# Two layers of a hybrid mixer and mixture-of-experts block: expert slots in units of 32, a fused output projection and second norm, and expert weights on two queues

## The chip, the cores and the metric

The kernel runs on one core of a Trainium2 chip. The metric is the device time of one launch in microseconds. Three runs of the kernel before took 3148.7, 3151.72 and 3160.25 us; their median is 3151.72 us.

## What is computed

The program holds 768 tokens (512 latent tokens `x`, 256 context tokens `ctx`) of width 1024 in float32 and runs two layers over them. In the second layer only the latent tokens are carried to the output. The reference, cut to what matters here:

```python
def hybrid_layer(x, cx, ...):
    hx = modulate(rms_norm(x, norm1_g), mx[0], mx[1])
    ...                                                  # projections, two attentions, a convolution, a recurrence
    x = x + mx[2] * (jnp.concatenate([y_glob, y_conv, y_win, y_rec], axis=-1) @ w_out)
    tokens = modulate(rms_norm(x, norm2_g), mx[3], mx[4]).reshape(b * n, d)
    if with_ctx:                                         # layer 0 only
        ...
        tokens = jnp.concatenate([tokens, hc2], axis=0)
    f = moe_ffn(tokens, router_w, ...)
    x = x + mx[5] * f[:b * n].reshape(b, n, d)

def moe_ffn(h, ...):
    scores = sigmoid(h @ router_w)                       # 64 experts, 8 of them chosen for each token
    ...
    shared = (silu(h @ sh_gate) * (h @ sh_up)) @ sh_down
    return routed_experts(h, idx, w, w_gate, w_up, w_down) + shared

# for every expert e and every token t that chose it, summed into row t:
#   hid = silu(h[t] @ w_gate[e]) * (h[t] @ w_up[e]);  y = (hid @ w_down[e]) * weight(t, e)
```

`w_gate[e]` and `w_up[e]` are 1024 x 256, `w_down[e]` is 256 x 1024: 1 MiB each, so 3 MiB for each of 64 experts and 192 MiB in each layer. Layer 0 routes 768 x 8 = 6144 token rows of 4096 bytes, layer 1 routes 512 x 8 = 4096.

## The kernel before

Every stage is a block of five instruction streams (`stage`, L159 is the branch into and out of it) with a barrier behind it. A layer is: first norm, projections, attention, convolution, recurrence, output projection, second norm, routing with the shared expert, routed experts, and the sum of the experts' results (`combine`). `tiles_out(layer)` is the number of 128-token tiles that are carried on: 6 in layer 0, 4 in layer 1.

**Output projection** (`out_projection`, L1473 and on). SyncE loads `w_out` in two halves of 512 columns (`load_w_out`). TensorE goes through all tiles of the first half and then all of the second, 8 matmuls of 128x512 for each (L1487). VectorE multiplies each result by the gate row and adds it to `x` (`gated_add`, L1437 and L1438).

**Second norm** (`norm_rows`, called with kind 3 from `moe`). TensorE spreads four modulation rows over the partitions (`broadcast_row`, L337), ScalarE squares and sums each tile (L408), then there is one square root for all tiles (L410), then VectorE scales and shifts tile by tile (L441, L442), TensorE transposes (L399), ScalarE copies the transposed tile out of PSUM (L414), and SyncE stores the rows to HBM as `h_rows` (L380).

**Routing** (`route_and_share`). It computes the choice of experts, sorts the experts by the number of their tokens, and writes the list of experts by position (`expert`), so that position 0 is the expert with most tokens.

**Routed experts** (`routed_experts`, L1848 and on). The work is a fixed list of blocks of 128 slots, made at build time by `block_plan`. A table gives each position a capacity in halves of 64 slots: `HALVES`. A position with an even number of halves has whole blocks; two odd halves of two positions share one block. Layer 0 has 66 blocks (11 of them shared), layer 1 has 47 (19 shared); the last block of each, that of position `last_whole`, runs in a loop at the end (`more`), which would also take the tokens beyond a capacity. For block b:

- VectorE compares slot numbers with ranks (`find`, L2015 and L2021), TensorE turns this into token numbers and weights (`slots_of`, L2155), and VectorE writes the index columns (`place_in`). This runs three blocks ahead (`SEEK`).
- GpSimd gathers the 128 rows from `h_rows` (L1954), TensorE transposes them (`turn`, L2166) and ScalarE copies them to `rowsT` (L2103).
- TensorE multiplies by the gate and up weights (`gate_up`): 8 matmuls of 512 columns, L2186, for a whole block. In a shared block each of the 8 steps is two matmuls with 64 weight columns, one for each expert, that write the partitions 0 to 63 and 64 to 127 of one PSUM tile (L2181). float32 matmuls show as two records each.
- ScalarE and VectorE make the hidden values (L2118, L2086, L2090), TensorE transposes them (L2196), ScalarE copies (L2125), and TensorE multiplies by the down weights (`down`, L2215 or L2211).
- ScalarE scales the result (L2112, in `finish`) and GpSimd adds it to `expert_sums` in HBM by an indirect DMA with addition (L1965); each of these waits until the one before has landed. Slots without a token go to spare rows, so this transfer always has 128 rows, while a gather skips them.

TensorE's order in an iteration is: `gate_up(b)`, `turn(b+1)`, `slots_of(b+3)`, `down(b-1)`, `turn_hidden(b)`. There are four buffers of expert weights (`NW = 4`, tiles `moe_w_gu`, `moe_w_down`, `ex_w_gu`, `ex_w_down`). The first two experts are loaded in the routing stage. SyncE loads the others in the order of their first use:

```python
for n in range(2, N_EXP - 1):
    if n >= NW:
        sp.wait_ge(gu_done, last_use[n - NW] + 1)
    load_gate_up(sp, A, layer, r, ORDER[n], w_gu[n % NW], gu_in[n % NW])
    if n >= NW:
        sp.wait_ge(y_done, last_use[n - NW] + 1)
    load_down(sp, A, layer, r, ORDER[n], w_down[n % NW], dn_in[n % NW])
```

So 61 experts of a layer are loaded in this stage ahead of the closing loop, two before it and one in the loop.

## Time and profile before

| | |
|---|---|
| median of three runs | 3151.72 us |
| profiled execution: time | 3149.4 us |
| profiled execution: span | 3147.6 us |
| TensorE, VectorE, ScalarE, GpSimd busy | 83%, 38%, 23%, 18% |
| weight loads and other plain DMAs (q1) | 529.56 MB, 44.3% of 16 engines |
| indirect DMAs (q0) | 101.22 MB, 13.6% of 16 engines |
| mean granted clock | 0.894 |

Places in the span, in us from its start: output projection of layer 0 at 641 to 739, its second norm to 768, routing to 884, routed experts to 1716; in layer 1 output projection at 2231 to 2302, second norm to 2323, routing to 2405, routed experts to 3120.

A row of the trace names the line, the engine, the operation, the tile written and the tiles read (`out<-in`), the shape and a count. "Idle before" is the time the engine stood still just before, with what ended it. PE is TensorE's matmul side, PEld its weight loads, DVE VectorE, ACT ScalarE, POOL GpSimd, SPq the queue of SyncE.

### The profile page before, as it was taken

What the parts mean: (1) busy time and instruction counts of PE and PEld (TensorE: products, weight loads), DVE (VectorE), ACT (ScalarE), POOL (GpSimd) and SP (SyncE); (2) the same over time, 40 slices, a digit from 0 to 9 for tenths busy, and PEclk for the clock granted to TensorE, in tenths of its full rate; (3) what the DMA queues carried; (4) which work ended last, traced back from release to release, by engine and by line L of the source; (5) the groups of instructions that cost most, each with busy time, mean ns of one, the idle gap of its engine ahead of it and who ended that gap; (6) DMA issues with size and microseconds to landing.
All of it is one profiled execution on the core that took longest, in us unless ns stands there. A gap on an engine that the chain in (4) does not pass through costs nothing. (4 is left out here: it accounts for less than half of the span.)

```text
span 3147.6 us, 32375 instructions
## 1 busy us (share of the span) xinstructions
PE 2617.4 (83%) x11060; PEld 1449.5 (46%) x11061; DVE 1185.0 (38%) x2575; ACT 716.1 (23%) x1103; POOL 561.0 (18%) x348
## 2 busy tenths in 40 slices
PE   5999857687979999999995699866776888888884
PEld 2587534434534444454443368534443333444332
DVE  3557669523432222222222467567233111111112
ACT  2123642201012222222221222633010121111110
POOL 0023006100012222222221005024000121121110
PEclk7999978787989999999998799977777998999997
DMA  5110015223158889999995211033234799999994
GB/s 202 51 44 27 1 51 187 88 54 120 65 210 283 269 263 375 368 376 354 362 360 174 73 54 41 1 103 116 54 144 177 266 375 372 367 369 362 365 363 153
DMA packets 194087, 632.84 MB, mean 201 GB/s; under 512 B 40821, under 2 KB 104821, under 8 KB 143113
## 3 DMA queue, kind: packets, MB, share of 16 engines
q1 hardware_dynamic: 161098, 529.56, 44.3%
q0 software_dynamic: 32832, 101.22, 13.6%
q8 instruction: 94, 1.54, 0.2%
q14 instruction: 63, 0.52, 0.0%
HBM read 569.89 MB, written 79.17 MB: 206 GB/s over the span
## 5 line engine op out<-in xcount | busy, mean ns | idle before, releaser
L2086 DVE TENSOR_TENSOR ex_sig<-ex_sig,ex_ps_g 128x256 f32<-128x256 f32 x111 | 46.8, 421 | 1074.0 <-ACT ex_sig L2118 1074.0
L2186 PE MATMUL ex_ps_g<-moe_w_gu,ex_rowsT 128*128 128x512 f32 x704 | 315.1, 601 | 5.4 <-DMA moe_w_gu<-in_exp_w_up 2.9
L1954 POOL DMA_INDIRECT ex_rows<-h_rows,ex_at_in x113 | 155.1, 1373 | 836.5 <-DVE ex_at_in L2043 805.5
L2186 PE MATMUL ex_ps_g<-ex_w_gu,ex_rowsT 128*128 128x512 f32 x592 | 260.2, 592 | 0.0
L537 PE MATMUL p_ps<-w_in_t,hT 128*128 128x256 f32 x1056 | 230.8, 380 | 3.7 <-PE p_ps L537 3.1
L1965 POOL DMA_INDIRECT expert_sums<-ex_res,ex_at_out x111 | 175.7, 1583 | 323.9 <-DMA expert_sums<-ex_res,ex_at_out 188.6
L2118 ACT ACTIVATE ex_sig<-ex_ps_g 128x256 f32<-128x256 f32 x111 | 42.7, 385 | 782.2 <-PE ex_ps_g L2186 479.7
L2181 PE MATMUL ex_ps_g<-moe_w_gu,ex_rowsT 128*64 128x512 f32 x496 | 174.5, 671 | 51.9 <-DMA ex_w_gu<-in_exp_w_up 33.0
L537 PEld LDWEIGHTS p_ps<-w_in_t,hT 128*128 128x128 f32 x1056 | 199.6, 190 | 35.2 <-issue 8.6
L2186 PEld LDWEIGHTS ex_ps_g<-moe_w_gu,ex_rowsT 128*128 128x128 f32 x704 | 132.7, 194 | 157.2 <-issue 153.6
L2181 PE MATMUL ex_ps_g<-ex_w_gu,ex_rowsT 128*64 128x512 f32 x464 | 166.7, 672 | 37.8 <-DMA ex_w_gu<-in_exp_w_up 21.0
L539 PE MATMUL p_ps<-hT,w_in_t 128*128 128x512 f32 (+1 forms) x544 | 189.6, 509 | 5.7 <-PEq L166 3.7
L2112 ACT ACTIVATE ex_res<-ex_ps_y,ex_wt 128x1024 f32<-128x1024 f32 x111 | 123.7, 1114 | 299.6 <-PE ex_ps_y L2215 215.6
L2186 PEld LDWEIGHTS ex_ps_g<-ex_w_gu,ex_rowsT 128*128 128x128 f32 x592 | 109.9, 191 | 123.9 <-issue 123.9
L2215 PE MATMUL ex_ps_y<-moe_w_down,ex_hid 128*128 128x512 f32 x352 | 161.7, 602 | 0.0
L1487 PE MATMUL out_ps<-w_out_t,yT 128*128 128x512 f32 x320 | 143.4, 612 | 15.6 <-DMA w_out_t<-in_w_out 15.6
L2103 ACT ACTIVATE ex_rowsT<-ex_ps_x 128x1024 f32<-128x1024 f32 x111 | 113.7, 1024 | 160.2 <-PE ex_ps_x L2166 160.2
L539 PEld LDWEIGHTS p_ps<-hT,w_in_t 128*128 128x128 f32 x544 | 103.2, 191 | 91.6 <-issue 86.2
L2166 PEld LDWEIGHTS ex_ps_x<-cst,ex_rows 128*128 128x128 f32 x888 | 114.0, 190 | 67.6 <-issue 62.3
L2215 PE MATMUL ex_ps_y<-ex_w_down,ex_hid 128*128 128x512 f32 x296 | 136.1, 602 | 2.3 <-ACT ex_hid L2125 2.3
L2166 PE MATMUL ex_ps_x<-cst,ex_rows 128*128 128x128 f32 x888 | 121.0, 280 | 5.2 <-DMA ex_rows<-h_rows,ex_at_in 5.2
L1317 PE MATMUL rec_ps_s<-rec_qe,rec_ke 128*128 128x128 f32 x560 | 94.3, 329 | 32.0 <-DVE p_feat L1216 27.7
(367 smaller groups left out, 3606.3 us busy)
## 6 DMA issues: line engine op xcount, KB each, us to landing
moe_w_gu<-in_exp_w_gate SPq DMA_DIRECT2D x64, 1024.0 KB, 13.1
moe_w_gu<-in_exp_w_up SPq DMA_DIRECT2D x64, 1024.0 KB, 18.2
moe_w_down<-in_exp_w_down SPq DMA_DIRECT2D x64, 1024.0 KB, 13.6
ex_w_gu<-in_exp_w_gate SPq DMA_DIRECT2D x64, 1024.0 KB, 12.1
ex_w_gu<-in_exp_w_up SPq DMA_DIRECT2D x64, 1024.0 KB, 16.1
ex_w_down<-in_exp_w_down SPq DMA_DIRECT2D x64, 1024.0 KB, 15.6
rec_w_mod<-in_w_mod SPq DMA_DIRECT2D x80, 512.0 KB, 4.8
w_in_t<-in_w_in SPq DMA_DIRECT2D x22, 1024.0 KB, 5.5
```

The costliest lines, as they stand in the source:

```text
L537: last = nc.tensor.matmul(ps[:, n % 8, 0:width], hT[:, k, t0:t0 + P], w[:, c % 2, k, :], start=(k == 0), stop=(k == KT - 1))
L539: last = nc.tensor.matmul(ps[:, n % 8, 0:width], w[:, c % 2, k, col:col + P], hT[:, k, t0:t0 + width], start=(k == 0), stop=(k == KT - 1))
L1317: last = nc.tensor.matmul(ps_s[:, m % 2, gg, n * P:(n + 1) * P], ke[:, lev % 2, i, gg, :], qe[:, lev % 2, G * i + gg, :, :].rearrange("p h ...
L1487: last = nc.tensor.matmul(ps[:, n % 4, :], yT[:, k, i * P:(i + 1) * P], w[:, h, k, :], start=(k == 0), stop=(k == KT - 1))
L1954: pool.indirect_dma_start(out=rows[:, b % 2, :], out_offset=None, in_=h_dram[:, :], in_offset=bass.IndirectOffsetOnAxis(ap=at_in[:, b, :], ...
L1965: pool.indirect_dma_start(out=y_dram[:, :], out_offset=bass.IndirectOffsetOnAxis(ap=at_out[:, b, :], axis=0), in_=res[:, b % 2, :], in_off ...
L2103: nc.scalar.activation(rowsT[:, :], ps_x[:, :], ACT.Copy).then_inc(rowsT_done, 1)
L2112: nc.scalar.activation(res[:, b % 2, :], ps_y[:, :], ACT.Copy, scale=wt[:, b, :]).then_inc(res_done, 1)
L2166: last = nc.tensor.transpose(ps_x[:, k * P:(k + 1) * P], every(rows[:, b % 2, :], KT, k), ident)
L2181: last = nc.tensor.matmul(ps_g[h * HALF:(h + 1) * HALF, 0:2 * HID], rowsT[:, k * P + h * HALF:k * P + (h + 1) * HALF], w_gu[n % NW][:, :, ...
L2186: last = nc.tensor.matmul(ps_g[:, 0:2 * HID], rowsT[:, k * P:(k + 1) * P], w[:, :, k, :], start=(k == 0), stop=(k == KT - 1))
L2215: last = nc.tensor.matmul(ps_y[:, h * BANK:(h + 1) * BANK], hid[:, b % 2, m * P:(m + 1) * P], w_down[load_of[b][0] % NW][:, m, h * BANK:(h ...
```

## The change

1. Capacities are counted in quarters of 32 slots (`QUARTERS`). A block now holds one piece of 4 quarters or two pieces of two positions: 3+1, 2+2 or 1+3 quarters. `block_plan` builds groups by remainders and interleaves them so that the number of new experts keeps pace with the number of blocks. Layer 0 has 57 blocks and layer 1 has 40, the closing one included.
2. A piece of 96 columns is issued as a matmul with 64 columns and one with 32 (`column_tiles`), so a 3+1 block has three matmuls in each step: 64, 32 and 32 columns.
3. `out_projection` and the second `norm_rows` are one stage, `out_and_norm`, which goes tile by tile; the square root is taken for each tile. `w_out` lies in the space of `p_tok`; one tile `rowsT` serves as both norms' output and the mixers' output, and later holds the fourth expert buffer.
4. SyncE issues the gate weights only. ScalarE issues the up weights behind its sigmoid and the down weights in `finish`.

The number of blocks by pieces, worked out from the two plans (without the closing block of each layer):

| | whole | two matmuls a step | three matmuls a step | new experts a block |
|---|---|---|---|---|
| layer 0 before | 54 | 11 | 0 | 0 or 1, and 2 in a block of two new ones |
| layer 0 after | 28 | 11 | 17 | 0 to 2, mostly 1 |
| layer 1 before | 27 | 19 | 0 | 1 or 2, once 0 |
| layer 1 after | 10 | 17 | 12 | 1 or 2 |

```diff
-HALVES = ((5,) + (3,) * 11 + (2,) * 42 + (1,) * 10, (3,) * 2 + (2,) * 26 + (1,) * 36)
+QUARTERS = ((9,) + (6,) * 3 + (5,) * 8 + (4,) * 16 + (3,) * 25 + (2,) * 11, (5,) * 2 + (4,) * 9 + (3,) * 15 + (2,) * 31 + (1,) * 7)
...
+    for p in rest[1]:
+        t = rest[3].pop(0)
+        groups.append(whole(t, p) + [((t, base(t), 3), (p, base(p), 1))])
+    while len(rest[3]) >= 4:
+        a, b, c, d = [rest[3].pop(0) for _ in range(4)]
+        groups.append(whole(a, b, c, d) + [((a, base(a), 3), (b, base(b), 1)), ((b, base(b) + 1, 2), (c, base(c), 2)), ((d, base(d), 3), (c, base(c) + 2, 1))])
...
+    while groups:
+        group = min(groups, key=lambda g: abs((n + loads(g)) * all_blocks - (len(plan) + len(g)) * all_loads))
...
+def column_tiles(c, n):
+    return [(c, n)] if n in (QUART, 2 * QUART, P) else [(c, 2 * QUART), (c + 2 * QUART, n - 2 * QUART)]
...
@@ gate_up
+                    for k in range(KT):
+                        for n, (_, _, c, size) in zip(load_of[b], spans(PLAN[b])):
+                            for at, cols in column_tiles(c, size):
+                                last = nc.tensor.matmul(ps_g[at:at + cols, 0:2 * HID], rowsT[:, k * P + at:k * P + at + cols],
                                                         w_gu[n % NW][:, :, k, :], start=(k == 0), stop=(k == KT - 1))
...
@@ SyncE, routed experts
-                    load_gate_up(sp, A, layer, r, ORDER[n], w_gu[n % NW], gu_in[n % NW])
-                    if n >= NW:
-                        sp.wait_ge(y_done, last_use[n - NW] + 1)
-                    load_down(sp, A, layer, r, ORDER[n], w_down[n % NW], dn_in[n % NW])
+                    load_gate_up(sp, A, layer, r, ORDER[n], w_gu[n % NW], gu_in[n % NW], (0,))
...
@@ ScalarE, finish(b)
                     act.wait_ge(y_done, b + 1)
+                    for n in range(NW, N_EXP - 1):
+                        if last_use[n - NW] == b:
+                            load_down(act, A, layer, r, ORDER[n], w_down[n % NW], dn_in[n % NW])
...
@@ ScalarE, main loop
+                for n in range(2, NW):
+                    load_gate_up(act, A, layer, r, ORDER[n], w_gu[n % NW], gu_in[n % NW], (1,))
+                    load_down(act, A, layer, r, ORDER[n], w_down[n % NW], dn_in[n % NW])
...
                     nc.scalar.activation(sig[:, :], ps_g[:, 0:HID], ACT.Sigmoid).then_inc(sig_done, 1)
+                    for n in range(NW, N_EXP - 1):
+                        if last_use[n - NW] == b:
+                            load_gate_up(act, A, layer, r, ORDER[n], w_gu[n % NW], gu_in[n % NW], (1,))
...
@@ out_and_norm, TensorE
+                spread_rows(0, 2)
+                for n, (i, h) in enumerate(jobs):
...
+                    if i == 0:
+                        spread_rows(2 * n + 2, 2 * n + 4)
+                    elif h:
+                        turn(i - 1)
+                turn(tiles - 1)
...
@@ out_and_norm, VectorE, for each tile i
+                    for h in range(2):
...
+                        gated_add(nc.vector, o, g, gate, ps[:, n % 4, :], i, h, tmp[:, :]).then_inc(added, 1)
+                    dve.wait_ge(squared, i + 1)
+                    nc.vector.tensor_scalar(rs[:, i:i + 1], ss[:, i:i + 1], 1.0 / D, EPS, ALU.mult, ALU.add).then_inc(varied, 1)
+                    dve.wait_ge(rooted, i + 1)
+                    o.then(nc.vector.reciprocal(rs[:, i:i + 1], rs[:, i:i + 1]))
...
```

The order of instructions at three places. First TensorE around the output projection and second norm of layer 0, before (the matmuls into `out_ps` are the projection, those into `row_ps_0` the spread rows, those into `hT_ps_0` the transposes) and after (`on_ps` the projection, `on_ps_t` spread rows and transposes in turn):

```order
L1475 UNCONDITIONAL_BRANCH
L337 MATMUL out_ps_row<-mods,cst 128x512 x4
L1487 MATMUL out_ps<-w_out_t,yT 128x512 x96
L159 UNCONDITIONAL_BRANCH
L385 UNCONDITIONAL_BRANCH
L337 MATMUL row_ps_0<-mods,cst 128x512 x8
L399 MATMUL hT_ps_0<-cst,h_tok_0 128x128 x48
```

```order
L1518 UNCONDITIONAL_BRANCH
L358 MATMUL on_ps_t<-mods,cst 128x512 x4
L1547 MATMUL on_ps<-p_tok,rowsT 128x512 x8
L358 MATMUL on_ps_t<-mods,cst 128x512 x4
L1547 MATMUL on_ps<-p_tok,rowsT 128x512 x8
L358 MATMUL on_ps_t<-mods,cst 128x512 x4
L1547 MATMUL on_ps<-p_tok,rowsT 128x512 x16
L1535 MATMUL on_ps_t<-cst,on_h_tok 128x128 x8
L1547 MATMUL on_ps<-p_tok,rowsT 128x512 x16
L1535 MATMUL on_ps_t<-cst,on_h_tok 128x128 x8
```

The transposes of a tile now stand behind the projection of the next tile, and only the last tile's are left behind the last projection.

Second, TensorE at the first shared block of layer 0, before and after (each row is one step of `gate_up` or part of it; the first number of a shape is the number of weight columns):

```order
L2215 MATMUL ex_ps_y<-moe_w_down_0,ex_hid 128x512 x4
L2196 MATMUL ex_ps_h<-cst,ex_mixed 128x128 x2
L2181 MATMUL ex_ps_g<-moe_w_gu_0,ex_rowsT 64x512 x16
L2166 MATMUL ex_ps_x<-cst,ex_rows 128x128 x8
```

```order
L2314 MATMUL ex_ps_y<-moe_w_down_0,ex_hid 128x512 x4
L2299 MATMUL ex_ps_h<-cst,ex_mixed 128x128 x2
L2288 MATMUL ex_ps_g<-ex_w_gu_0,ex_rowsT 64x512
L2288 MATMUL ex_ps_g<-ex_w_gu_0,ex_rowsT 32x512
L2288 MATMUL ex_ps_g<-rowsT,ex_rowsT 32x512
L2288 MATMUL ex_ps_g<-ex_w_gu_0,ex_rowsT 64x512
L2288 MATMUL ex_ps_g<-ex_w_gu_0,ex_rowsT 32x512
L2288 MATMUL ex_ps_g<-rowsT,ex_rowsT 32x512
```

Within a step the width of the weights now changes from 64 to 32 columns and back; before, it changed only between steps of different kinds. The three pieces of a step write the partitions 0 to 63, 64 to 95 and 96 to 127.

Third, ScalarE in one iteration of the experts' loop of layer 0, before and after:

```order
L2118 ACTIVATE ex_sig<-ex_ps_g 128x256
L2103 ACTIVATE ex_rowsT<-ex_ps_x 128x1024
L2112 ACTIVATE ex_res<-ex_ps_y,ex_wt 128x1024
L2125 ACTIVATE ex_hid<-ex_ps_h 128x256
```

```order
L2223 ACTIVATE ex_sig<-ex_ps_g 128x256
L1947 TENSOR_LOAD moe_expert
L1953 ISA
L1953 DMA moe_w_gu_0<-in_exp_w_up 128x2048
L2202 ACTIVATE ex_rowsT<-ex_ps_x 128x1024
L1959 ISA
L1959 DMA moe_w_down_0<-in_exp_w_down 128x2048
L2214 ACTIVATE ex_res<-ex_ps_y,ex_wt 128x1024
L2233 ACTIVATE ex_hid<-ex_ps_h 128x256
```

Two DMA issues, each behind the reading of an expert's number, stand between ScalarE's four operations; each comes ahead of a copy that others wait for.

## Rows read from the trace of the kernel before

**Rows 1.** Busy time of each engine in stretches of the experts' stages.
```profile
core 0: us, PE busy (x) PEld busy (x) DVE busy (x) ACT busy (x) POOL busy (x), PEclk, DMA share, GB/s
893.00:901.00 8.00, 2.70 (x14) 2.20 (x14) 3.30 (x13) 0.00 (x0) 1.54 (x1) 0.50 1.01 425
902.00:1676.00 774.00, 762.15 (x2892) 371.64 (x2893) 171.52 (x652) 178.18 (x256) 195.87 (x127) 0.99 0.92 319
1200.00:1600.00 400.00, 394.85 (x1456) 196.46 (x1453) 91.52 (x346) 94.23 (x135) 105.18 (x67) 1.00 1.02 364
2423.00:3080.00 657.00, 574.89 (x2234) 260.13 (x2234) 111.80 (x476) 125.19 (x180) 123.10 (x89) 0.92 0.95 345
2480.00:3050.00 570.00, 492.63 (x1916) 223.14 (x1911) 97.88 (x417) 108.02 (x156) 108.50 (x78) 0.92 1.01 368
2430.00:2478.00 48.00, 47.57 (x200) 21.67 (x199) 10.29 (x44) 10.16 (x15) 9.42 (x7) 1.00 0.48 140
```

**Rows 2.** Longest waits in layer 1's experts, 2480 to 3080: us, times, longest.
```profile
PE ex_ps_g L2181 <- DMA ex_w_gu<-in_exp_w_up: 48.4, 9, 13.7
```

**Rows 3.** TensorE in order of time, one whole and one shared block: start us, us.
```profile
1000.70 7.03 PE L2186 MATMUL ex_ps_g<-ex_w_gu,ex_rowsT 128*128 128x512 f32 x16
1007.57 1.04 PE L2166 MATMUL ex_ps_x<-cst,ex_rows 128*128 128x128 f32 x8
...
1012.59 7.03 PE L2186 MATMUL ex_ps_g<-ex_w_gu,ex_rowsT 128*128 128x512 f32 x16
...
1024.33 7.09 PE L2181 MATMUL ex_ps_g<-ex_w_gu,ex_rowsT 128*64 128x512 f32 x32
1031.35 1.15 PE L2166 MATMUL ex_ps_x<-cst,ex_rows 128*128 128x128 f32 x8
...
1036.50 1.02 PE L2186 MATMUL ex_ps_g<-moe_w_gu,ex_rowsT 128*128 128x512 f32 x2
```

**Rows 4.** Scatters, lines of 1200 to 1600 and 2480 to 3050; the page's indirect queue.
```profile
L1965 POOL DMA_INDIRECT expert_sums<-ex_res,ex_at_out x33 | 52.3, 1585 | 86.2 <-DMA expert_sums<-ex_res,ex_at_out 71.7 <-ACT ex_res L2112 8.2 <-issue 6.3
L1965 POOL DMA_INDIRECT expert_sums<-ex_res,ex_at_out x39 | 61.7, 1582 | 100.7 <-ACT ex_res L2112 47.3 <-DMA expert_sums<-ex_res,ex_at_out 46.6 <-issue 6.8
q0 software_dynamic: 32832, 101.22, 13.6%
```

**Rows 5.** TensorE in the prologue: two steps of four matmuls of 32-partition columns.
```profile
17.18 1.90 PE L292 MATMUL mod_ps<-w_mod_t,cT 128*2 128x512 f32 x16 [1.28 <-DMA w_mod_t<-in_w_mod]
```

**Rows 6.** Weight loads of the transposes behind a whole and behind a shared block.
```profile
1007.14 0.19 PEld L2166 LDWEIGHTS ex_ps_x<-cst,ex_rows 128*128 128x128 f32 x1 [0.24 <-issue]
...
1031.35 0.95 PEld L2166 LDWEIGHTS ex_ps_x<-cst,ex_rows 128*128 128x128 f32 x8 [0.81 <-issue]
```

**Rows 7.** End of the output projection and second norm, layer 0, then layer 1.
```profile
737.62 0.69 DVE L1437 TENSOR_TENSOR out_tmp<-out_ps,out_gate 128x512 f32<-128x512 f32 x1 [5.45 <-PE out_ps L1487]
740.04 1.06 ACT L408 ACTIVATE h_sq<-x_res 128x1024 f32<-128x1024 f32 x1 [93.65 <-PEq L166]
744.54 3.78 PE L337 MATMUL row_ps<-mods,cst 2*128 2x512 f32 x8 [0.97 <-DVE mul_row L424]
749.51 0.16 DVE L430 TENSOR_SCALAR h_rstd<-h_ss 128x6 f32<-128x6 f32 x1
750.17 1.28 DVE L441 SCALAR_TENSOR_TENSOR h_tok<-x_res,h_rstd,mul_row 128x1024 f32<-128x1024 f32 x1
751.49 1.23 DVE L442 TENSOR_TENSOR h_tok<-h_tok,add_row 128x1024 f32<-128x1024 f32 x1
752.77 1.97 PE L399 MATMUL hT_ps<-cst,h_tok 128*128 128x128 f32 x8 [4.45 <-DVE h_tok L442]
...
767.45 1.02 ACT L414 ACTIVATE h2T<-hT_ps 128x1024 f32<-128x1024 f32 x1 [1.09 <-PE hT_ps L399]
...
2300.62 0.69 DVE L1437 TENSOR_TENSOR out_tmp<-out_ps,out_gate 128x512 f32<-128x512 f32 x1 [5.45 <-PE out_ps L1487]
...
2321.76 1.02 ACT L414 ACTIVATE h2T<-hT_ps 128x1024 f32<-128x1024 f32 x1 [1.43 <-PE hT_ps L399]
```

**Rows 8.** ScalarE's copy of the transposed rows, and a DMA issue.
```profile
1008.64 1.02 ACT L2103 ACTIVATE ex_rowsT<-ex_ps_x 128x1024 f32<-128x1024 f32 x1 [0.49 <-PE ex_ps_x L2166]
1014.18 0.34 SPq L1840 DMA_DIRECT2D moe_w_gu<-in_exp_w_gate  x1
```

More of the change, by code:

```diff
@@ L99, in block_plan, with spans @@
         plan += group
-        while n_light * len(heavy) < len(light) * (i + 1):
-            plan += light[n_light]
-            n_light += 1
-    return plan
+        n += loads(group)
+    return plan
+def spans(block):
+    return [(pos, at, sum(piece[2] for piece in block[:n]) * QUART, size * QUART) for n, (pos, at, size) in enumerate(block)]
+def column_tiles(c, n):
+    return [(c, n)] if n in (QUART, 2 * QUART, P) else [(c, 2 * QUART), (c + 2 * QUART, n - 2 * QUART)]
 def shape_constants():
@@ L215, in build @@
                 g["cum"] = sb(f"log_gate_sums{layer}", [P, 2, NT, 2, P + 1], stack=mix)
[L216 to L219 removed]
+                with nc.sbuf_tensor(f"w_in_t{layer}", [P, 2, KT, CW], F32) as w:
+                    norm_rows(nc, A, g, layer, 0, "norm1_g", g["rowsT"], None, NT, w)
+                    projections(nc, A, g, layer, g["rowsT"], w)
+                g["yT"] = g["rowsT"]
                 attention(nc, A, g, layer)
@@ L1826, in first_uses @@
     for block in block_plan(layer):
-        for pos, _ in block:
+        for pos, *_ in block:
             if pos not in order:
@@ L1859, in routed_experts @@
     NB, SEEK, NW = len(PLAN), 3, 4
-    PLAN.append(((last_whole(layer), 0), (last_whole(layer), 1)))
+    PLAN.append(((last_whole(layer), 0, 4),))
     NF = NB + 1
     W_MORE = (N_EXP - 1) % NW
-    shared = [pos[0] != pos[1] for pos in ([half[0] for half in block] for block in PLAN)]
-    load_of = [[ORDER.index(pos) for pos in dict.fromkeys(half[0] for half in block)] for block in PLAN]
+    load_of = [[ORDER.index(piece[0]) for piece in block] for block in PLAN]
     last_use = [max(b for b in range(NF) if n in load_of[b]) for n in range(N_EXP)]
@@ L2028, in place_in @@
                     dve.wait_ge(slots, b + 1)
-                    if shared[b]:
-                        for h in range(2):
-                            last = v.tensor_copy(slot[h * HALF:(h + 1) * HALF, b, :], ps_i[h * HALF:(h + 1) * HALF, h * N_VALS:(h + 1) * N_VALS])
-                    else:
-                        last = v.tensor_copy(slot[:, b, :], ps_i[:, 0:N_VALS])
+                    for h, (_, _, c, n) in enumerate(spans(PLAN[b])):
+                        last = v.tensor_copy(slot[c:c + n, b, :], ps_i[c:c + n, h * N_VALS:(h + 1) * N_VALS])
                     last.then_inc(copied, 1)
@@ L2151, in slots_of @@
                         pe.wait_ge(copied, b)
-                    for h in range(2 if shared[b] else 1):
-                        e = expert_at(pe, r, PLAN[b][h][0])
+                    for h, (pos, *_) in enumerate(PLAN[b]):
+                        e = expert_at(pe, r, pos)
                         for i in range(tiles):
```

202 lines of the change are left out of this document (124 added, 78 removed).

## The prediction

> **What bounds the kernel now.** I read the busy table first, stage by stage, because the page's 83% for TensorE is a mean over stages with different limits; then the waits, then TensorE in order of time. In layer 0's experts TensorE never stops: busy 762.15 of 774.00 us for 65 blocks, 11.9 us a block, while the DMA share is 0.92 over the whole and full (1.02) from 1200 to 1600 [rows 1]. So layer 0 is at TensorE's limit with the DMA engines close behind. In layer 1 it is the other way: from 2480 to 3050 the DMA share is 1.01, TensorE is busy 492.63 of 570.00, and its long stops end with weights landing, 13.7 us the longest [rows 1, 2]. Layer 1 is at the DMA limit, except that from 2430 to 2478 the DMA engines are half idle (0.48) [rows 1]: the first blocks use experts 0 and 1 again, so no buffer comes free until the third block. Around the second norm TensorE mostly waits for VectorE: 30 us in layer 0, 22 in layer 1 [rows 7].
>
> **Blocks, TensorE's side.** A whole block takes 1012.59 - 1000.70 = 11.89 us from one `gate_up` to the next, one that holds a shared `gate_up` 1036.50 - 1024.33 = 12.17 [rows 3]. Layer 0 goes from 65 to 56 blocks: 28 x 11.9 + 28 x 12.2 = 675 us instead of 774. That takes a step of 64, 32 and 32 columns to cost what a step of 64 and 64 costs. No row shows this mix. The nearest rows: two 64-column pieces on separate columns run at once, 7.02 us to the next step's start against 6.87 for one whole piece [rows 3]; and four pieces on separate columns run at once, 16 records of 512 columns in 1.90 us, where one after the other at 0.43 each they would take 6.9 [rows 5]. The lower bound is therefore 0 more than a two-piece block (nothing excludes a small gain, but the stream of 512 columns sets the step). The upper bound is that the change of width makes the 64-column piece and the 32-column pieces take turns. I take the lower one: all rows with pieces on separate columns show them together. The rows in which a new width waits for the old one, the weight load that stands 0.81 us instead of 0.24 [rows 6], use the same columns, and so can't tell the one reason from the other. The Trainium skill speaks against it (TensorEngine Tiling (Array Packing), Key Properties): a change of tiling mode, unlike a change of tile, drains TensorE. By that rule each step would cost twice. It is the first rival below.
>
> **Blocks, the DMA side.** Nearly pure weight loads run at 425 GB/s [rows 1]. From 1200 to 1600 364 x 0.4 = 145.6 MB moved. In it are 33 scatters of 0.524 MB [rows 4], 17.3 MB; the other 128.3 MB at 425 take 302 us, which leaves 98 / 33 = 3.0 us a scatter. From 2480 to 3050 209.8 MB moved with 39 scatters [rows 1, 4], and the same sum gives 3.2. (The indirect queue's 101.22 MB are 113 scatters and the 10240 routed rows, so a gather costs by tokens, not by blocks [rows 4].) I take 3.1 us for a scatter; its bytes alone at 425 would be 1.2, the other bound. Layer 0 after: 61 experts x 3.146 MB + 25.2 MB of gathers = 217 MB, 511 us, + 56 x 3.1 = 684 us. It can start at 885 and pauses some 4 us until the first block frees a buffer, so the last weights land near 1573. TensorE's 675 us from 902 end at 1577, plus 3 for the first block at the lower clock. Two limits this close with only four buffers between them don't overlap perfectly; I add 12 us and get 1592 where 1676 stood: **-84 us** (between -70 and -99).
>
> Layer 1 after: 191.9 + 16.8 MB = 208.7 MB, 491 us, + 39 x 3.1 = 612, against 634 before, so -22. The half-idle start, 48 x 0.52 = 25 us [rows 1], shrinks to about 8, since expert 0 is done after block 0 and one new expert in two has its buffer at once: -17. For lumps (two new experts in a block, four buffers) I give back 4: **-35 us** (-18 to -45).
>
> **Output projection and norm.** Layer 0: from the last projection matmul (737.6) to the last copy's end (768.5) is 30.9 us [rows 7]. After the change only the last tile's chain is left: gated add 1.4, square and sum 1.25, scale, root and reciprocal 750.17 - 749.51 = 0.66, two VectorE steps 2.55, transposes 1.97, copy 1.02, links 0.2: 9.1 us. Saved 21.8. Into TensorE's stream come five transposes at some 1.0 (1.04 in [rows 3]) and four spreads that stood in the norm, 3.78 us for eight records at the lower clock [rows 7], so 5 + 5 us, and a barrier of 0.7 goes: **-13**. The chain of one tile, 6 us, hides under the 13.7 us of the next tile's two projections; TensorE's wait for it is nil. Layer 1: 22.2 - 9.1 saved, three transposes and one spread added, 4.5 us, barrier 0.7: **-9**. The second half of `w_out` is needed one job earlier than before, that is 6.9 us [rows 3], which bounds what it can cost in a layer; before, no job waited for it, so I take 0. The route stage and all others stay; table loads of ScalarE are as many as before.
>
> **Queues.** ScalarE's issues cost 0.34 us each [rows 8] plus the reading of the expert's number, some 0.9 together. Behind the sigmoid this delays the copy of transposed rows, which now ends at 1009.66, while `gate_up` starts at 1012.59 [rows 3, 8]: 2.9 us of cover. In `finish` it delays the scaled result, needed a block later. So 0 on the path; without the cover it would be at most 0.9 x 95 blocks = 86 us. At its start ScalarE has four issues ahead of the first copy, some 4 us, while the first gather is still on its way. The gain in DMA rate is 0: the engines are full already.
>
> **Sum.** -84 - 35 - 13 - 9 = -141 us on the profiled execution's 3149.4 us gives **3008 us**. That execution stands 2.3 us below the median of the three runs, which I leave.
>
> **Rivals.** *The widths take turns* (slower). Each of the 8 steps of `gate_up` and 4 of `down` would take two turns of 2 x 0.43 us with a tail of 0.15 each (7.02 - 6.87), 2.0 us instead of 0.88: 12 x 1.13 = 13.6 us a three-piece block. Layer 0 has 17: +231, so TensorE needs 675 + 231 = 906 instead of 774, +132 us, with the DMA engines waiting. Layer 1 has 12, eight of them in its first 13 blocks: those take 13 x 12.1 + 109 = 266 us, the rest is bound by 41 loads at 7.4 + 26 gathers and scatters at 4.1, 410 us, together 676 + 3 against 657: +20. With the -22 of the norm that is +130: **3280 us** (3240 to 3310). For it: [rows 6], and the Trainium skill's rule above. Against it: [rows 5], and that every width change seen shares columns. It decides as soon as a turn costs over a third of the full doubling. If the pieces run together but a change of width costs its tail of 0.15 twice a step, it is 3.6 us a block, +60 in layer 0 only: 3068.
>
> *The scatters become the chain.* GpSimd already waits 71.7 us in 33 scatters for the one before to land, at 12 us a block [rows 4]. With three queues of work on the same engines a scatter gets a smaller share and may land later. If its period grows from 12 to 13.5 us, layer 0 needs 56 x 13.5 = 756 instead of 690: **3075 us**. The Trainium skill's rule for this (DMA: Bandwidth & Descriptors, Queues, rings and completion order): each engine takes the rings that have work in turn. Against it: SyncE's and ScalarE's loads stop when buffers are full, which gives the share back.
>
> *It does not do what it says:* a capacity is too small on the chip. Running the reference's routing gives sorted counts that all fit, the tightest 160 of 160 and 32 of 32 in layer 1. One token over costs one more pass of the closing loop, some 20 us: 3030.
>
> **Chances.** Forecast 0.55, turns 0.31, tails 0.05, scatters 0.07, an extra pass 0.02. The forecast's own range is 2980 to 3045. The likeliest one is 3008. To leave out no more than 2 in 10 the range must reach into the turns: 2980 to 3285 leaves out 0.05 below and 0.14 above. A measurement of this kernel tells 0.5%, 16 us, from no change: faster 0.65, same 0.04 (turns that cost a third), slower 0.31.
>
> **What would show it.** The busy table of layer 0's experts should have TensorE and the DMA engines both full and end some 84 us sooner; layer 1's a DMA share near 1 from the first 10 us. TensorE in order of time decides between forecast and first rival: a three-piece `gate_up` takes 7.1 us (right) or about 16 (wrong). Between the last projection and the route stage there should be 9 to 10 us. GpSimd's wait for its own scatters should stay near 2 us each; 4 or more means the second rival. The forecast is wrong if three-piece steps exceed 1.2 us, or if the copies of ScalarE turn up among TensorE's waits.

## The result, and the profile after

3290.4 us (median of 4 runs, 3285.7 to 3297.9) against 3154.2 (4 runs, 3148.7 to 3160.3): **slower by 4.3%**, ratio 1.0434, interval [1.0405, 1.0462]. The profiled execution took 3297.9 us, span 3295.7. This is the first rival, worked out at 3280, and not the forecast of 3008; it lies 5 us above the top of the stated range, 3285.

The experts' stages after, in the view of [rows 1]: busy time of each engine, the clock, the DMA share and GB/s. Each stretch runs from the first to the last sigmoid of a layer's blocks, which marks the same place in every kernel below.

```profile
core 0: us, PE busy (x) PEld busy (x) DVE busy (x) ACT busy (x) POOL busy (x), PEclk, DMA share, GB/s
910.00:1794.00 884.00, 883.38 (x3415) 309.25 (x3415) 153.16 (x594) 152.82 (x220) 162.92 (x108) 1.00 0.79 270
2555.00:3222.00 667.00, 619.25 (x2476) 206.05 (x2478) 98.39 (x423) 105.57 (x152) 101.46 (x74) 0.97 0.90 331
```

In layer 0 TensorE is busy 883 of 884 us while the DMA share fell to 0.79: fewer blocks and fewer bytes, and yet longer. In layer 1 it is busy 619 of 667 us. So the time is in what TensorE does. Here are its rows in order of time: a three-piece `gate_up`, the start of a two-piece one, and a three-piece `down`. Each matmul of 512 columns shows as two records; in the rows `128*64 ... x3` the first two records are those of the 64-column tile and the third is that of a 32-column tile; the last row, where the view ends, has the 64-column tile's two alone.

```profile
start us, us, engine line op out<-in xcount [idle before <-releaser]
924.56 1.62 PE L2288 MATMUL ex_ps_g<-ex_w_gu,ex_rowsT 128*64 128x512 f32 x3
925.57 0.62 PE L2288 MATMUL ex_ps_g<-rowsT,ex_rowsT 128*32 128x512 f32 x1
926.02 0.59 PE L2288 MATMUL ex_ps_g<-ex_w_gu,ex_rowsT 128*32 128x512 f32 x1
926.03 0.59 PE L2288 MATMUL ex_ps_g<-rowsT,ex_rowsT 128*32 128x512 f32 x1
926.55 1.62 PE L2288 MATMUL ex_ps_g<-ex_w_gu,ex_rowsT 128*64 128x512 f32 x3
...
940.45 0.82 PE L2274 MATMUL ex_ps_x<-cst,ex_rows 128*128 128x128 f32 x5
...
945.43 0.64 PE L2288 MATMUL ex_ps_g<-rowsT,ex_rowsT 128*64 128x512 f32 x1
945.43 0.64 PE L2288 MATMUL ex_ps_g<-moe_w_gu,ex_rowsT 128*64 128x512 f32 x1
945.91 0.59 PE L2288 MATMUL ex_ps_g<-rowsT,ex_rowsT 128*64 128x512 f32 x1
945.91 0.59 PE L2288 MATMUL ex_ps_g<-moe_w_gu,ex_rowsT 128*64 128x512 f32 x1
...
991.20 8.01 PE L2314 MATMUL ex_ps_y<-moe_w_down,ex_hid 128*64 128x512 f32 x24
...
1011.48 1.07 PE L2288 MATMUL ex_ps_g<-rowsT,ex_rowsT 128*64 128x512 f32 x2
```

Read the start times. Two tiles of 64 start together (945.43, 945.43). The two tiles of 32 also start together (926.02, 926.03). But 64 and 32 never do: a step starts at 924.56 with the 64-column tile, whose two records take 1.07 us; its 32-column tiles follow at 925.57, as those end; and the next step starts at 926.55. A step is 1.99 us, the `gate_up` 940.45 - 924.56 = **15.89 us** where the two-piece one takes 7.02, and the `down` 8.0 where it takes 3.65. That is 8.87 + 4.36 = 13.2 us a block; the rival said 13.6. The weight load of the first 32-column tile of a step (925.57) has stood 0.81 us, the same wait as at the width change in [rows 6].

The output projection's end in layer 0, which answers to [rows 7]:

```profile
start us, us, engine line op out<-in xcount [idle before <-releaser]
749.70 4.88 PE L1547 MATMUL on_ps<-p_tok,rowsT 128*128 128x512 f32 x11
...
754.62 0.69 DVE L1458 TENSOR_TENSOR on_tmp<-on_ps,on_gate 128x512 f32<-128x512 f32 x1 [5.45 <-PE on_ps L1547]
...
760.48 1.97 PE L1535 MATMUL on_ps_t<-cst,on_h_tok 128*128 128x128 f32 x8 [5.00 <-DVE on_h_tok L1618]
762.49 1.02 ACT L1560 ACTIVATE rowsT<-on_ps_t 128x1024 f32<-128x1024 f32 x1 [3.93 <-PE on_ps_t L1535]
764.25 0.33 SPq L1691 DMA_DIRECT2D rt_w<-in_router_w  x1
```

From the last projection (754.6) to the last copy's end (763.5) is 8.9 us; 9.1 was predicted. The fused stage starts at 649.9, so it takes 114.4 us where the two stages took 769.3 - 641.6 = 127.7: -13.3. In layer 1 it is 82.7 for 91.8: -9.1. Both terms stand.

Where the difference of the two spans lies, from the first (F) and last (L) sigmoid of each layer:

| | before | after | |
|---|---|---|---|
| start to F of layer 0 | 911.7 | 910.4 | -1.3 |
| layer 0, F to L | 764.6 | 883.5 | **+118.9** |
| L of layer 0 to F of layer 1 | 757.1 | 761.1 | +4.0 |
| layer 1, F to L | 646.8 | 666.6 | **+19.8** |
| L of layer 1 to the end | 67.4 | 74.1 | +6.7 |
| span | 3147.6 | 3295.7 | +148.1 |

The third row hides two costs beside the fusion's -9. The first block of layer 1 is a three-piece one, and its `gate_up` lies ahead of the first sigmoid. It takes 2554.90 - 2537.57 = 17.3 us, where before a whole one took 2433.24 - 2423.39 = 9.9: +7.5, the turns again. (Both begin at the lower clock: 0.55 and 0.50 were granted in their first 4 us.) The closing loop of layer 0 starts 4.6 us later after the last sigmoid (see the last part).

```profile
2537.57 17.39 PE L2288 MATMUL ex_ps_g<-moe_w_gu,ex_rowsT 128*64 128x512 f32 x48 [1.11 <-ACT ex_rowsT L2202]
2554.90 1.16 PE L2274 MATMUL ex_ps_x<-cst,ex_rows 128*128 128x128 f32 x8
```

The first row hides the fusion's -13: the recurrence, which nothing touched, ended 8.3 us later in this execution. The nine profiles of kernels with the fused stage reach F of layer 0 between 898.5 and 910.4, the three without between 911.7 and 915.9, so such a row scatters by some 10 us and is no finding.

### The profile page after: what moved, and what is told of

Read it like the earlier page. It is cut to its first block and busy times, and to the rows that moved or that the text cites. A ratio compares the mean times of both kernels' runs of the same rounds, so it can differ in the third digit from the quotient of the medians.

```text
span 3295.7 us, 34405 instructions
## 1 busy us (share of the span) xinstructions
PE 2806.6 (85%) x11920; PEld 1339.0 (41%) x11921; DVE 1157.8 (35%) x2489; ACT 672.3 (20%) x1047; POOL 507.9 (15%) x316
## 5 line engine op out<-in xcount | busy, mean ns | idle before, releaser
L2288 PE MATMUL ex_ps_g<-moe_w_gu,ex_rowsT 128*64 128x512 f32 (+2 forms) x1456 | 621.4, 610 | 11.6 <-DMA moe_w_gu<-in_exp_w_gate 5.9
L2288 PE MATMUL ex_ps_g<-rowsT,ex_rowsT 128*64 128x512 f32 (+2 forms) x736 | 352.3, 609 | 16.3 <-DMA moe_w_gu<-in_exp_w_gate 16.3
L2288 PE MATMUL ex_ps_g<-ex_w_gu,ex_rowsT 128*64 128x512 f32 (+2 forms) x704 | 334.3, 605 | 5.7 <-DMA rowsT<-in_exp_w_gate 5.7
L2314 PE MATMUL ex_ps_y<-moe_w_down,ex_hid 128*64 128x512 f32 (+2 forms) x728 | 313.6, 607 | 6.5 <-DMA ex_w_down<-in_exp_w_down 4.0
L2288 PEld LDWEIGHTS ex_ps_g<-moe_w_gu,ex_rowsT 128*64 128x64 f32 (+2 forms) x1456 | 156.2, 139 | 302.1 <-issue 295.1
L558 PE MATMUL p_ps<-w_in_t,rowsT 128*128 128x256 f32 x1056 | 230.8, 380 | 3.7 <-PE p_ps L558 3.1
L558 PEld LDWEIGHTS p_ps<-w_in_t,rowsT 128*128 128x128 f32 x1056 | 199.6, 190 | 35.2 <-issue 8.6
L560 PE MATMUL p_ps<-rowsT,w_in_t 128*128 128x512 f32 (+1 forms) x544 | 191.9, 513 | 5.8 <-PEq L186 3.7
L2314 PE MATMUL ex_ps_y<-rowsT,ex_hid 128*64 128x512 f32 (+2 forms) x368 | 179.0, 611 | 11.9 <-DMA moe_w_down<-in_exp_w_down 11.8
L2314 PE MATMUL ex_ps_y<-ex_w_down,ex_hid 128*64 128x512 f32 (+2 forms) x352 | 169.2, 605 | 0.2 <-issue 0.2
## 6 DMA issues: line engine op xcount, KB each, us to landing
ex_w_gu<-in_exp_w_gate SPq DMA_DIRECT2D x32, 1024.0 KB, 13.1
ex_w_gu<-in_exp_w_up ACTq DMA_DIRECT2D x32, 1024.0 KB, 12.2
```

What stands on the lines that cost most here:

```text
L558: last = nc.tensor.matmul(ps[:, n % 8, 0:width], hT[:, k, t0:t0 + P], w[:, c % 2, k, :], start=(k == 0), stop=(k == KT - 1))
L560: last = nc.tensor.matmul(ps[:, n % 8, 0:width], w[:, c % 2, k, col:col + P], hT[:, k, t0:t0 + width], start=(k == 0), stop=(k == KT - 1))
L2288: last = nc.tensor.matmul(ps_g[at:at + cols, 0:2 * HID], rowsT[:, k * P + at:k * P + at + cols], w_gu[n % NW][:, :, k, :], start=(k == 0), ...
L2314: last = nc.tensor.matmul(ps_y[at:at + cols, h * BANK:(h + 1) * BANK], hid[:, b % 2, m * P + at:m * P + at + cols], w_down[n % NW][:, m, h ...
```

## Experiments

Lengths of the experts' stages (F to L) of all kernels, from one profile each, with the medians of their runs and the ratio to the kernel before on the same chip (its medians there were 3151 to 3155 us). The profile of e_halves, at 3077.6 us, is 15 us below the median of its runs, so its two lengths are short by some part of that.

| kernel | us | ratio, interval | layer 0 | layer 1 |
|---|---|---|---|---|
| before | | | 764.6 | 646.8 |
| the change | 3290.4 | 1.0434 [1.0405, 1.0462] | 883.5 | 666.6 |
| e_all32 | 2990.4 | 0.9469 [0.9444, 0.9493] | 680.4 | 584.6 |
| e_grouped | 3210.0 | 1.0180 [1.0150, 1.0209] | 837.9 | 636.8 |
| e_halves | 3092.6 | 0.9808 [0.9783, 0.9834] | 750.6 | 610.1 |
| e_all32_1q | 3140.9 | 0.9961 [0.9945, 0.9977] | 695.4 | 713.5 |
| e_1q_late | 2983.7 | 0.9453 [0.9429, 0.9476] | 663.6 | 591.2 |
| e_down_act | 2982.4 | 0.9454 [0.9435, 0.9473] | 666.6 | 586.5 |
| e_halves_1q | 3127.6 | 0.9916 [0.9895, 0.9937] | 756.6 | 648.5 |
| e_unfused | 3017.2 | 0.9568 [0.9547, 0.9589] | 686.1 | 585.9 |
| e_before_late | 3122.3 | 0.9907 [0.9888, 0.9926] | 756.5 | 630.1 |
| e_one_queue | 3445.5 | 1.0933 [1.0909, 1.0957] | 907.9 | 803.0 |

### Is it the mix of widths?

**e_all32.** A block with an odd piece uses tiles of 32 columns alone.

```diff
-def column_tiles(c, n):
-    return [(c, n)] if n in (QUART, 2 * QUART, P) else [(c, 2 * QUART), (c + 2 * QUART, n - 2 * QUART)]
+def tiles_of(load_of, block):
+    pieces = [(n, c, size) for n, (_, _, c, size) in zip(load_of, spans(block))]
+    width = QUART if any(size // QUART % 2 for _, _, size in pieces) else 2 * QUART
+    return [(n, at, min(size, width) if size < P else P) for n, c, size in pieces for at in ([c] if size == P else range(c, c + size, width))]
...
+                        for n, at, cols in tiles_of(load_of[b], PLAN[b]):
```

> A block that holds an odd piece uses tiles of 32 columns only, four a step (a three-quarter piece as 32, 32, 32), so that no block mixes 32 and 64 columns; all else as in the change. Theory (unequal widths take turns, equal widths run side by side): its gate_up goes from 15.89 us to 7.1, its down from 8.0 to 3.6, layer 0's experts from 911 us to about 700, and the whole from 3290 to between 3005 and 3045 (the forecast of 3008 and the 8 us by which the stages before the projection ended late). Rival A (it is not the mix, a tile of 32 columns is slow beside any other): four of them a step are no faster than one after the other in pairs, 1.7 us a step or more, gate_up 13.8 us or more, the whole 3240 or more. Rival B (the records themselves, 33% more weight loads and matmuls to issue): gate_up between 8 and 10 us, the whole 3060 to 3110.

**e_grouped.** The same tiles as the change, but the loop over k runs inside the width, in `gate_up` and likewise in `down`.

```diff
+def width_runs(load_of, block):
+    tiles = [(n, at, cols) for n, (_, _, c, size) in zip(load_of, spans(block)) for at, cols in column_tiles(c, size)]
+    return [[t for t in tiles if t[2] == width] for width in sorted({t[2] for t in tiles}, reverse=True)]
...
-                    for k in range(KT):
-                        for n, (_, _, c, size) in zip(load_of[b], spans(PLAN[b])):
-                            for at, cols in column_tiles(c, size):
+                    for run in width_runs(load_of[b], PLAN[b]):
+                        for k in range(KT):
+                            for n, at, cols in run:
...
```

> The same tiles of 64, 32 and 32 columns, but all steps of the 64-column tile first and then all steps of the two 32-column ones, so that the width changes once or twice in a gate_up and not sixteen times. Theory (turns, each 2 x 0.43 us, and 0.13 us at each of the two changes in a step of 1.98 us): the two turns stay, 8 x 1.72 = 13.8 us a gate_up and 6.9 a down, 3.0 us a block less than now; 17 blocks of layer 0 give -51 us, the 12 of layer 1 little, so 3230 to 3250. Rival (the widths can run together, and each change costs 0.55 us): without the changes gate_up takes 7 to 8 us, and the whole falls to about 3020.

TensorE in order of time in the same block, first of e_all32, then of e_grouped:

```profile
start us, us, engine line op out<-in xcount [idle before <-releaser]
923.25 0.63 PE L2289 MATMUL ex_ps_g<-ex_w_gu,ex_rowsT 128*32 128x512 f32 x3
...
923.71 0.60 PE L2289 MATMUL ex_ps_g<-ex_w_gu,ex_rowsT 128*32 128x512 f32 x3
...
924.13 0.60 PE L2289 MATMUL ex_ps_g<-ex_w_gu,ex_rowsT 128*32 128x512 f32 x3
...
930.26 1.16 PE L2276 MATMUL ex_ps_x<-cst,ex_rows 128*128 128x128 f32 x8
```

```profile
start us, us, engine line op out<-in xcount [idle before <-releaser]
913.79 7.63 PE L2294 MATMUL ex_ps_g<-ex_w_gu,ex_rowsT 128*64 128x512 f32 x17
...
926.84 0.59 PE L2294 MATMUL ex_ps_g<-ex_w_gu,ex_rowsT 128*32 128x512 f32 x1
926.84 0.59 PE L2294 MATMUL ex_ps_g<-rowsT,ex_rowsT 128*32 128x512 f32 x1
927.27 0.59 PE L2294 MATMUL ex_ps_g<-ex_w_gu,ex_rowsT 128*32 128x512 f32 x1
927.27 0.59 PE L2294 MATMUL ex_ps_g<-rowsT,ex_rowsT 128*32 128x512 f32 x1
927.80 1.16 PE L2280 MATMUL ex_ps_x<-cst,ex_rows 128*128 128x128 f32 x8
```

e_all32's block does the same work with more instructions, four matmuls a step, and its `gate_up` takes 930.26 - 923.25 = **7.01 us**. Records of 32 columns come every 0.43 us, four at a time. So neither a narrow tile nor the number of records costs anything here: the mix does, and the whole falls to 2990 us, 9% below the change and 15 us below the expected range. Rivals A and B are out.

e_grouped changes the width twice in a `gate_up` and not sixteen times, and it takes 927.80 - 913.79 = **14.01 us**: one turn of 7.0 for the 64-column tile and one of 7.0 for the two of 32. The price of the change splits: 7.0 us, the larger part, is work of the two widths one after the other, and 15.89 - 14.01 = 1.9 us for 14 changes fewer, 0.13 each, is the changing itself. The rival (0.55 a change, and overlap without them) expected 7 to 8 us and did not come, but this run is no clean test of it: here the 32-column tiles are issued behind all eight steps of the 64-column tile, and no run has equal widths in that order to show that they would still overlap. That the two widths don't run side by side rests on the change's own rows, where every 32-column tile starts as the 64-column tile's records end, and on e_all32. The whole came to 3210, lower than the 3230 to 3250 expected: layer 0 gave -46 of the expected -51, but layer 1, where I expected little, gave -30; why so much is open.

### What did the queues do?

**e_halves.** Fusion, planner and two queues kept, but slots in units of 64.

```diff
-QUARTERS = ((9,) + (6,) * 3 + (5,) * 8 + (4,) * 16 + (3,) * 25 + (2,) * 11, (5,) * 2 + (4,) * 9 + (3,) * 15 + (2,) * 31 + (1,) * 7)
+HALVES = ((5,) + (3,) * 11 + (2,) * 42 + (1,) * 10, (3,) * 2 + (2,) * 26 + (1,) * 36)
+QUARTERS = tuple(tuple(2 * n for n in layer) for layer in HALVES)
...
+    odd = [p for p in range(N_EXP) if size[p] % 4]
+    pairs = list(zip(odd[0::2], odd[1::2]))
+    groups = [whole(p, q) + [((p, base(p), 2), (q, base(q), 2))] for p, q in pairs]
```

> The change without its quarter units: slots come in units of 64 with the capacities of the kernel before (65 and 46 blocks and the closing one), planned by the change's rule of loads against blocks; output projection fused with the second norm and the queues' split stay. Theory: the fusion's -22 us and nothing from the queues in layer 0, up to -10 in layer 1's start (first loads stand in two queues, and blocks alternate new and old experts from the first): 3115 to 3140. Rival (the split of the queues costs the experts, by ScalarE's reading of expert numbers or by slower scatters): 3150 or more, and the stage of layer 0's experts longer than its 787 us.

**e_all32_1q.** e_all32 with one queue, as before.

```diff
-                    load_gate_up(sp, A, layer, r, ORDER[n], w_gu[n % NW], gu_in[n % NW], (0,))
+                    load_gate_up(sp, A, layer, r, ORDER[n], w_gu[n % NW], gu_in[n % NW])
+                    if n >= NW:
+                        sp.wait_ge(y_done, last_use[n - NW] + 1)
+                    load_down(sp, A, layer, r, ORDER[n], w_down[n % NW], dn_in[n % NW])
...
-                for n in range(2, NW):
-                    load_gate_up(act, A, layer, r, ORDER[n], w_gu[n % NW], gu_in[n % NW], (1,))
-                    load_down(act, A, layer, r, ORDER[n], w_down[n % NW], dn_in[n % NW])
...
```

> As the kernel with 32-column tiles only in blocks with an odd piece, but all expert weights on SyncE's queue again, in the order of the kernel before. Theory (the engines that move the data are the limit, not the queue; ScalarE's issues are hidden): within 10 us of it either way. Rival (with one queue a down load that waits for its buffer holds back the next gate and up loads, which costs where blocks bring one or two new experts in turn): 20 us or more slower. Other rival (ScalarE's issues delay its copies): faster by 10 to 60 us.

The theory missed both. e_halves came to 3093, 22 us below the range, and one queue cost e_all32 **150 us**, 129 of it in layer 1. The theory that a split of queues is worth nothing, because the engines that move the data are full, fell with it: on one queue they are not full. What came is the rival put on record for e_all32_1q, a down load that holds back the next gate and up loads. Layer 1 of e_all32_1q: its stretch, then TensorE's waits, then those of SyncE's queue (us in total, times, longest):

```profile
2346.00:3060.00 714.00, 504.88 (x2754) 207.50 (x2748) 98.46 (x423) 105.06 (x151) 101.25 (x74) 0.85 0.87 310
```

```profile
PE ex_ps_g L2284 <- DMA moe_w_gu<-in_exp_w_up: 124.1, 16, 15.5
PE ex_ps_g L2284 <- DMA ex_w_gu<-in_exp_w_up: 74.0, 10, 15.6
```

```profile
SPq L1949 <- PE ex_ps_y L2309: 509.0, 35, 25.7
SPq L1949 <- PE ex_ps_g L2284: 39.7, 3, 22.4
```

TensorE waits for up weights. SyncE's queue stands, 509 us in 35 waits, for `ex_ps_y`, the `down` product whose end frees a *down* buffer. In the code that wait sits between two experts' loads, and since `down(b-1)` is issued behind `gate_up(b)`, it ends a block later than the wait for the gate and up buffer. The loads behind it in the queue stand as long, though the gate and up buffer they need is mostly free by then: SyncE's queue waits for one only 3 times, 39.7 us. Two readings are left: the order in the queue, or the number of queues. Three kernels tell them apart.

**e_1q_late.** e_all32_1q with each down load one place later.

```diff
+            def down_of(sp, n):
+                if n >= NW:
+                    sp.wait_ge(y_done, last_use[n - NW] + 1)
+                load_down(sp, A, layer, r, ORDER[n], w_down[n % NW], dn_in[n % NW])
...
                     load_gate_up(sp, A, layer, r, ORDER[n], w_gu[n % NW], gu_in[n % NW])
-                    if n >= NW:
-                        sp.wait_ge(y_done, last_use[n - NW] + 1)
-                    load_down(sp, A, layer, r, ORDER[n], w_down[n % NW], dn_in[n % NW])
+                    if n > 2:
+                        down_of(sp, n - 1)
+                down_of(sp, N_EXP - 2)
```

> 32-column tiles only in blocks with an odd piece, and all expert weights on SyncE's queue, but the down load of an expert is issued behind the gate and up loads of the next one. Theory (head of the line: on one queue a down load that waits for its buffer, two products after the gate and up buffer is free, holds the next gate and up loads back; that made 3141 of 2990): most of the loss comes back, 2990 to 3040, and TensorE's waits of 195 us for up weights in layer 1 fall below 110. Rival (two queues move more at once than one, 383 GB/s against 326 in layer 1): it stays at 3110 to 3150.

**e_down_act.** SyncE loads gate and up, ScalarE the down weights alone.

```diff
-                    load_gate_up(sp, A, layer, r, ORDER[n], w_gu[n % NW], gu_in[n % NW], (0,))
+                    load_gate_up(sp, A, layer, r, ORDER[n], w_gu[n % NW], gu_in[n % NW])
...
-                    load_gate_up(act, A, layer, r, ORDER[n], w_gu[n % NW], gu_in[n % NW], (1,))
...
```

> 32-column tiles only in blocks with an odd piece; gate and up weights on SyncE's queue, down weights alone on ScalarE's. Theory (only the down load's wait must leave SyncE's queue): the same as with up and down on ScalarE's, 2975 to 3005. Rival (the gain is that gate and up travel on two queues at once): 3050 or more. Other rival (ScalarE's issues cost something where experts change often): 2950 to 2975.

**e_before_late.** The kernel before with e_1q_late's edit alone.

```diff
...
-                    if n >= NW:
-                        sp.wait_ge(y_done, last_use[n - NW] + 1)
-                    load_down(sp, A, layer, r, ORDER[n], w_down[n % NW], dn_in[n % NW])
+                    if n > 2:
+                        down_of(sp, n - 1)
+                down_of(sp, N_EXP - 2)
```

> The kernel before with one edit: the down load of an expert is issued behind the gate and up loads of the next one, still all on SyncE's queue. Theory (its layer 1 too loses time at the head of that queue: 35 us is what two queues gave the units-of-64 kernel, 3093 against 3128): 3110 to 3130, all of it in layer 1's experts. Rival (in units of 64 the gain of two queues came from the first blocks' loads standing in two queues, which one queue does not give): 3145 to 3160.

One queue in the other order gives 2984 us, as good as two (2990): 157 us from moving an instruction. Layer 1 of e_1q_late, the same views:

```profile
2318.00:2909.00 591.00, 493.95 (x2744) 203.92 (x2746) 98.37 (x423) 105.07 (x151) 101.24 (x74) 0.92 1.01 376
```

```profile
PE ex_ps_g L2289 <- DMA moe_w_gu<-in_exp_w_up: 59.9, 14, 10.5
PE ex_ps_g L2289 <- DMA ex_w_gu<-in_exp_w_up: 29.3, 7, 8.4
```

```profile
SPq L1949 <- PE ex_ps_y L2314: 308.9, 35, 20.9
```

The DMA share is 1.01 again on one queue, 376 GB/s as with two (377 in e_all32), and the two waits for up weights halve. So a second queue by itself is worth nothing, and the place of one wait in a queue is worth 713.5 - 591.2 = 122 us in layer 1. SyncE's queue still stands 309 us in 35 waits for `ex_ps_y` there: what counts is not how long a queue stands, but which loads stand behind. By the Trainium skill (Perfetto Trace Analysis, DMA Instruction — HWDGE (DVE, Sync)) the issuing sequencer itself waits for the semaphores ahead of a DMA, and turns to its next instruction only when it is done with this one. The trace agrees: the 509 us above are such waits, and the next expert's gate and up loads stood behind each. e_before_late shows the same in the kernel before: one edit, 3122 us, -29 (17 in layer 1, 8 in layer 0, where I expected none).

**e_halves_1q.** e_halves with one queue in the order of before, by e_all32_1q's edit.

```diff
-                    load_gate_up(sp, A, layer, r, ORDER[n], w_gu[n % NW], gu_in[n % NW], (0,))
+                    load_gate_up(sp, A, layer, r, ORDER[n], w_gu[n % NW], gu_in[n % NW])
...
+                    load_down(sp, A, layer, r, ORDER[n], w_down[n % NW], dn_in[n % NW])
```

> Units of 64, fused projection and norm, the change's planner, all expert weights on SyncE's queue: beside the kernel before, only the fusion and the order of blocks are new. Theory (fusion -22, and of the 62 us by which the units-of-64 kernel with two queues was faster, the rest came from the queues): 3125 to 3140. Rival (the order of blocks gave the rest, by its start with a shared block): 3090 to 3110.

3128 us: 35 more than with two queues, which the profiles place in layer 1 (648.5 against 610.1), and 25 less than before, which leaves some 3 us for the order of blocks beside the fusion's 22.

**e_one_queue.** The change, with its mixed widths, on one queue in the order of before.

```diff
-                    load_gate_up(sp, A, layer, r, ORDER[n], w_gu[n % NW], gu_in[n % NW], (0,))
+                    load_gate_up(sp, A, layer, r, ORDER[n], w_gu[n % NW], gu_in[n % NW])
...
+                    load_down(sp, A, layer, r, ORDER[n], w_down[n % NW], dn_in[n % NW])
```

> The change with its tiles of 64, 32 and 32 columns, but all expert weights on SyncE's queue in the order of before. Theory (in layer 0 TensorE's turns are the limit and the queue costs little; in layer 1 the head of the line costs about what it costs with 32-column tiles, 129 us, less what the turns hide, some 20 to 60): 3340 to 3400. Rival (turns and queue hide each other, since neither TensorE nor the data engines are full): within 20 us of 3290.

3446 us, 155 more than the change and above my range. I had taken the turns to hide part of the hold. In the sum they hide none of it: layer 1 has 803 us where the change has 667, 136 more, and with equal widths one queue cost 129. SyncE's queue stands 575 us for `ex_ps_y` in layer 1 where it stood 509. That fits a `down` buffer's wait that ends a block later, where a three-piece block takes TensorE 12.2 + 13.2 = 25.4 us; no run isolates it.

### The fusion by itself

**e_unfused.** e_all32 with the output projection and the second norm as in the kernel before.

```diff
-                out_and_norm(nc, A, g, layer, h_dram)
+                out_projection(nc, A, g, layer)
...
+        norm_rows(nc, A, g, layer, 3, "norm2_g", g["rowsT"], h_dram, tiles_out(layer))
         route_and_share(nc, A, g, layer, g["rowsT"], gate, y_dram, r)
```

> 32-column tiles only in blocks with an odd piece, two queues, but the output projection and the second norm as two stages, as in the kernel before. Theory (fusion is worth 13 in layer 0 and 9 in layer 1): 22 us slower than the fused one, 3005 to 3020. Rival (the second norm's stage let layer 1's weights and the clock recover, so that fusion gives back part): within 8 us of 2990.

27 us slower than e_all32. The stages themselves give 14.2 in layer 0 (128.2 against 114.0) and 7.7 in layer 1 (90.3 against 82.6), the 22 predicted; the other 5 lie in stages that the edit doesn't touch, where profiles scatter by more.

## Why the prediction was wrong, step by step

**The step that failed** is in *Blocks, TensorE's side*: "That takes a step of 64, 32 and 32 columns to cost what a step of 64 and 64 costs", and, between two bounds, "I take the lower one". Such a step costs 1.99 us and not 0.88. The reason given was that all rows with pieces on separate columns show them together [rows 5]. They do, but in every one of them the pieces are of equal width. The rows tested one thing, separate columns, and I used them for another, unequal widths. The one row with a change of width in it, the weight load of 0.81 us for 0.24 [rows 6], was set aside as explained by shared columns. It was the nearer neighbour: the change shows the same 0.81 us at 925.57, on separate columns. By the Trainium skill (TensorEngine Tiling (Array Packing), Key Properties) a change of tiling mode drains TensorE, while different tiles run in parallel. Both halves are in this trace: the drain at 924.56, 925.57 and 926.55, the tiles in parallel at 945.43. The turns had been given a chance of 0.31.

**The first rival, step by step.** 13.6 us a block: 13.2. Layer 0 +132: +118.9, with TensorE busy 883 of 884 us and the DMA engines waiting at 0.79, as it said. Norm -22: -22. Layer 1 +20, which was reckoned from the start of the first `gate_up` (2423.4 to 3080.2 before): measured so it is 2537.6 to 3221.6, +27; the +19.8 of the table leaves that `gate_up` out. That it comes so near is due to two misses that cancel. It was worked out with nothing for the queues; on one queue in the old order the same kernel is 136 us longer from F to L. The split took those back. So the total of 3280 (3290 measured) is owed in part to luck.

**Layer 0's blocks, without the mix.** e_all32 gives -84.2 where the forecast had **-84**. So close a match is in part luck: e_1q_late and e_down_act, with the same tiles and blocks, give -101 and -98.

**Layer 1's blocks.** Forecast -35 (-18 to -45); e_all32 -62.2. The DMA bound was right in kind (its share is 1.01) and in price: 377 GB/s for 585 us is 220.5 MB, 39 scatters carry 20.4 of them, the rest at 425 takes 471 us, which leaves 2.9 us a scatter for my 3.1. The error is in what stood beside the bound, 8 us for the start and 4 for lumps, and in reading the waits of [rows 2] as the DMA limit. e_before_late takes 17 us out of that stage by order alone: part of them was the queue's hold. The DMA share didn't show it: it is 1.01 at 368 GB/s in [rows 1], and 1.02 at 377 GB/s in e_before_late (2470 to 3023). A share near 1 still hid 2%.

**Queues.** This is a second step that failed, in the other direction: "The gain in DMA rate is 0: the engines are full already". They are full only while the queue feeds them. In layer 1 the change moves 331 GB/s, and on one queue in the old order 275; with equal widths it is 377 and 310. In the change the split is worth 155 us (e_one_queue). With equal widths e_1q_late and e_down_act show why: it takes the down load's wait out of the way of the next gate and up loads. My text asked what the move adds to ScalarE and never what it takes from behind a waiting instruction on SyncE. ScalarE's issues are nearly hidden, as forecast: e_down_act, with a third of the loads on ScalarE instead of two thirds, is 8 us faster (2982, where layer 0 has 667 for 680), and the two intervals overlap.

**Second rival.** GpSimd's wait for its own scatters in layer 0 is 40.1 us in 8 waits in the change, fewer but of 5 us, which by my own test (4 or more) would have been its sign. The sum speaks against it: before it was 123.4 in 41. It is no chain here. With equal widths (915 to 1565) it is 170.5 in 20 in e_all32, 209.8 in 26 in e_down_act and 63.0 in 25 in e_1q_late. The first two pass that test at 8 us each, yet e_down_act's layer 0 is only 3 us longer than e_1q_late's: waits of GpSimd that long cost next to nothing, and the test was a poor one. What makes e_all32's layer 0 the longest of the three (680 against 667 and 664) no run isolates; it alone issues up loads from ScalarE.

**Not foreseen.** The first block of layer 1 is a three-piece one, +7.5 us ahead of the first sigmoid. The closing loop of layer 0 starts 17.7 us after the last sigmoid (1793.9 to 1811.6) where it was 13.1 (1676.3 to 1689.4): TensorE there now waits 5.7 us for the last expert's down weights, with no such wait before. The same wait stands in layer 1, in the last row of the table. Even with it, e_all32 comes to 2990, where the forecast, whose step was that of equal widths, was 3008.

## What to carry to other kernels

When pieces share TensorE, give all pieces of a step one width, the narrowest that is needed: four tiles of 32 cost what two of 64 cost, and one of 64 beside two of 32 costs more than twice as much (1.99 us a step for 0.88). On a queue of loads look at what each wait holds back: put the load whose buffer comes free last behind the loads that are needed first, before thinking of a second queue; e_1q_late and e_down_act, at 5.5% under the kernel before, are the ones to keep. And when the rows next to an unknown cost all differ from it in the same respect, as equal from unequal widths, they don't bear on it, and the lower bound has no support from them.
